# HGRN: inter-tile product reads the f32 state itself, Pool folds the tile decays into the f32 queries, and VectorE's work between heads moves to other slots

**Trace summary.** The page is one execution under the profiler, slowest core; times in us unless marked ns, Lnnn a source line. Parts: engine busy times, 40 slices in busy tenths (PEclk is TensorE's granted clock), DMA queues, the critical chain, the costliest instruction groups (busy, mean ns, idle before and its releaser), DMA issues.

```text
span 1109.2 us, 22152 instructions; the slowest of 8 cores (1095.7 to 1109.2 us)
## 1 busy us (share of the span) xinstructions
PE 910.2 (82%) x5305; PEld 494.9 (45%) x5358; DVE 640.9 (58%) x1444; ACT 539.1 (49%) x1078; POOL 374.9 (34%) x456
## 2 busy tenths in 40 slices
PE   3899988888769886988998888889786688778797
PEld 1346444444335442434455554555443444444343
DVE  3324555655356677357226766667755478788535
ACT  3453555655355453244556564665643454444133
POOL 5011222323222555311103424334342355556500
PEclk9898899999789897999999998999988799899899
DMA  8291222222109424534254345443441754533654
GB/s 206 44 182 30 39 39 39 39 40 39 20 1 163 86 39 78 221 101 168 54 91 97 64 94 117 99 98 65 93 99 46 147 140 111 147 116 100 142 170 169
DMA packets 78806, 106.35 MB, mean 96 GB/s; under 512 B 4731, under 2 KB 63739, under 8 KB 78558
## 3 DMA queue, kind: packets, MB, share of 16 engines
q0 software_dynamic: 16960, 39.85, 23.2%
q1 hardware_dynamic: 61726, 65.08, 18.2%
HBM read 117.78 MB, written 26.98 MB: 131 GB/s over the span
## 4 chain that ended last, share of the span: by engine, by line
PE 52%; DVE 17%; issue 13%; ACT 6%; DMA 5%; POOL 4%; DVEq 2%; POOLq 0%; ACTq 0%; SPq 0%
PE bank L680 22%; PE bank L665 6%; PE bank L726 4%; DMA s_wr<-w_seq 3%; PE bank L775 3%; PE bank L712 2%; DVE s_AC L1623 2%; PE bank L756 2%; PE bank L757 1%; PE bank L476 1%; DVE s_t1t L1503 1%; DMA s_xtH<-x 1%; DVE s_SG L1680 1%; PE bank L743 1%; ACT s_junk L909 1%
## 5 line engine op out<-in xcount | busy, mean ns | idle before, releaser
L680 PE MATMUL bank<-s_xnT,s_wr 128*128 128x384 bf16 (+1 forms) x1889 | 413.1, 367 | 37.6 <-ACT s_v L965 9.5
L680 PEld LDWEIGHTS bank<-s_xnT,s_wr 128*128 128x128 bf16 x1920 | 184.7, 102 | 198.9 <-issue 77.3
L1680 DVE SCALAR_TENSOR_TENSOR s_SG<-s_SG,s_Rt,bank 128x128 f32<-128x128 f32 x128 | 44.2, 346 | 156.0 <-PE bank L757 110.3
L1144 ACT ACTIVATE s_Stt<-s_SG,s_Rt 128x128 f32<-128x128 f32 x120 | 47.7, 397 | 156.9 <-DVE s_SG L1680 155.0
L1935 POOL TENSOR_TENSOR s_SQ<-s_Oh 128x384 bf16<-128x384 f32 (+1 forms) x40 | 38.8, 970 | 159.2 <-ACT s_Oh L1156 150.2
L775 PE MATMUL bank<-s_Stt,s_QMf 128*128 128x128 f32 x240 | 57.4, 323 | 28.9 <-ACT s_Stt L1144 28.7
L1946 POOL TENSOR_TENSOR s_On<-s_Oh,s_ssh 128x384 bf16<-128x384 f32 (+1 forms) x40 | 39.6, 1006 | 107.3 <-ACT s_ssh L1169 87.4
L1888 POOL DMA_DIRECT2D s_wr<-w_seq x60 | 35.5, 592 | 118.2 <-PE bank L680 69.3
L1285 ACT ACTIVATE s_junk<-s_Y 128x512 bf16<-128x512 f32 x34 | 21.4, 630 | 91.2 <-DVE s_Y L1836 45.2
L1926 POOL TENSOR_TENSOR s_QMf<-s_QS,s_A 128x512 f32<-128x512 bf16 (+2 forms) x40 | 44.1, 1114 | 57.5 <-ACT s_Rt L1099 51.2
L991 ACT ACTIVATE s_Cd<-s_CF,s_DECb 128x257 bf16<-128x257 f32 x60 | 30.8, 513 | 59.1 <-DVE s_CF L1451 54.1
(11 more groups left out here) (271 smaller groups left out, 1931.7 us busy)
## 6 DMA issues: line engine op xcount, KB each, us to landing
s_wr<-w_seq POOLq DMA_DIRECT2D x60, 512.0 KB, 5.6
s_Y<-x SPq DMA_DIRECT2D x17, 512.0 KB, 7.0
y<-s_Y SPq DMA_DIRECT2D x17, 512.0 KB, 2.7
s_Sst<-sS SPq DMA_DIRECT2D x16, 512.0 KB, 6.1
sSo<-s_Sst SPq DMA_DIRECT2D x16, 512.0 KB, 3.7
s_Cst<-sC SPq DMA_DIRECT2D x16, 512.0 KB, 4.0
sCo<-s_Cst SPq DMA_DIRECT2D x16, 512.0 KB, 3.2
s_xtO<-x SPq DMA_DIRECT2D x9, 512.0 KB, 3.8
```

Of the source, the lines that this page charges most:

```text
L680: m = e.matmul(banks[b][:, 0:n], lhsT=wr[:, slot, k, :], rhs=xnT[:, k, c0:c0 + n], start=k == 0, stop=k == 7)
L1144: e.activation(func=AF.Copy, out=Stt[i % 2][:], in_=SG[:, h, :], scale=Rt[h % 2][:, i:i + 1]).then_inc(*a_tile.up(p, h, i, "St"))
L1680: e.scalar_tensor_tensor(out=SG[:, h, :], in0=SG[:, h, :], scalar=Rt[h % 2][:, i:i + 1], in1=banks[ringU.of("u", p, h, i)][:, 0:128], op0= ...
```

**Starting point.**

| | before |
|---|---|
| device time, median of 2 runs | 1110.97 us (1108.88 to 1113.06) |
| the profiled execution's own time | 1110.85 us |
| its span in the profile, slowest core | 1109.2 us (cores 1095.7 to 1109.2) |
| granted TensorE clock of the cores | 0.921 to 0.931 of full |
| busy: PE, VectorE, ScalarE, Pool | 910.2, 640.9, 539.1, 374.9 us |
| PE busy in 200:330 (130 us, HGRN of pass 0) | 102.9 us |
| PE busy in 700:800 (100 us, HGRN of pass 1) | 85.8 us |

**Computes.**

```
# q, k, lf (B,H,T,DK); v (B,H,T,DV); S is the state before the chunk
def step(S, inp):
    qc, kc, vc, fc = inp
    b = jnp.cumsum(fc, 2)
    D = jnp.exp(jnp.where(causal, b[:, :, :, None, :] - b[:, :, None, :, :], -jnp.inf))
    A = jnp.einsum('bhtk,bhsk,bhtsk->bhts', qc, kc, D)
    o = jnp.einsum('bhts,bhsv->bhtv', A, vc) + jnp.einsum('bhtk,bhkv->bhtv', qc * jnp.exp(b), S)
    kd = kc * jnp.exp(b[:, :, -1:] - b)
    S_new = jnp.exp(b[:, :, -1])[..., None] * S + jnp.einsum('bhsk,bhsv->bhkv', kd, vc)
    return S_new, o
# outside: logf = log(lb + (1-lb)*sigmoid(f)), k = (1-lb)*sigmoid(-f), q = silu(q); then
# oh = rmsnorm(o, h_norm) * silu(z)
```

**Modification.** The scaling of SG into Stt on ScalarE is gone. The inter-tile product on PE reads SG itself, and Pool multiplies, once for each head, the exponentials by the eight tile decays (`decays`, into QMf) and then the queries by that (`qmodf`, in place). VectorE's work between the tile operations is set out in two new lists of slots; in pass 1 the sample-state updates, two fillers, ScalarE's gates and copies of the sample states and Pool's decays of the sample states move to other slots. A tensor of the size of both Stt stands where they stood.

```diff
-            Stt = [sb("Stt%d" % i, [128, 128], F32, s3) for i in range(2)]
+            sb("gap", [128, 256], F32, s3)
...
         FILL = [[["f0"], ["f1"], ["x0"], ["x1"], ["q0"], ["q1"], ["z0", "c0"], ["z1", "c1"]],
-                [["f0", "f1"], ["f2", "q0"], ["q1", "q2"], ["x0"], ["x1"], ["x2", "c0"], ["z0", "c1"], ["z1", "z2", "c2"]]]
+                [["f0", "f1"], ["f2", "q0"], ["q1", "q2"], ["x0", "x1"], ["x2"], ["z0", "c0"], ["z1", "c1"], ["z2", "c2"]]]
...
                 if not first:
-                    e.wait_ge(*a_tile.at(p, h, i, "St"))
+                    if i > 0:
+                        e.wait_ge(*v_tile.at(p, h, i - 1, "G"))
                     e.wait_ge(*g_chain.at(p, h, "QMf", u))
-                    m = e.matmul(banks[bo][:, oc], lhsT=QMf[h % 2][:, cs], rhs=Stt[i % 2][:], start=False, stop=True)
+                    m = e.matmul(banks[bo][:, oc], lhsT=QMf[h % 2][:, cs], rhs=SG[:, h, :], start=False, stop=True)
...
-                        if p == 1 and h > 0 and s < 2:
-                            hs_update(h - 1, 2 * s)
-                            hs_update(h - 1, 2 * s + 1)
+                        if p == 1 and h > 0 and 0 < s < 3:
+                            hs_update(h - 1, 2 * s - 2)
+                            hs_update(h - 1, 2 * s - 1)
...
-            def state(p, h, i):
-
-                if p == 0 and i == 0:
-                    return
-                e.wait_ge(*a_chain.at(p, h, "Rt"))
-                if i > 0:
-                    e.wait_ge(*v_tile.at(p, h, i - 1, "G"))
-                elif h > 0 or p == 1:
-                    pass
-                if i > 1:
-                    e.wait_ge(*p_tile.at(p, h, i - 2, "o"))
-                elif h > 0:
-                    e.wait_ge(*p_tile.at(p, h - 1, 6 + i, "o"))
-                e.activation(func=AF.Copy, out=Stt[i % 2][:], in_=SG[:, h, :], scale=Rt[h % 2][:, i:i + 1]).then_inc(*a_tile.up(p, h, i, "St"))
...
-                        state(p, h, s)
...
                                 query(p, h + 1, 1)
+                            if nx:
+                                zgate(p, h + 1, 0)
                             if p == 1:
                                 conv_silu(p, h, 0)
-                                if nx:
-                                    hs_state(h, 0)
-                                    hs_state(h, 1)
-                            if nx:
-                                zgate(p, h + 1, 0)
                         elif s == 7:
                             if p == 0:
                                 conv_silu(p, h, 0)
-                            else:
-                                if not nx:
-                                    hs_state(h, 0)
-                                    hs_state(h, 1)
+                            if nx:
+                                zgate(p, h + 1, 1)
+                            if p == 1:
                                 conv_silu(p, h, 1)
-                            if nx:
-                                for u in range(1, nu):
-                                    zgate(p, h + 1, u)
+                                hs_state(h, 0)
+                                hs_state(h, 1)
+                                if nx:
+                                    zgate(p, h + 1, 2)
...
-                if p + i > 0:
-                    e.wait_ge(*a_tile.at(p, h, i, "St"))
...
+            def between0(h, s):
+
+                if s == 0 and h > 0:
+                    squares(0, h - 1, 1)
+                    if h == 1:
+                        fold()
+                elif s == 1 and h < 7:
+                    diag(0, h + 1)
+                elif s == 3 and h < 7:
+                    sums(0, h + 1, 0)
+                    sums(0, h + 1, 1)
+                elif s == 4:
+                    if h < 7:
+                        centre(0, h + 1)
+                    xm(0, h, 0)
+                elif s == 5:
+                    xm(0, h, 1)
+                    if h > 0:
+                        mix(0, h - 1, 0)
+                    squares(0, h, 0)
+                elif s == 6:
+                    if h > 0:
+                        mix(0, h - 1, 1)
+                    if h < 7:
+                        kmod(0, h + 1, 0)
+                        kmod(0, h + 1, 1)
+                elif s == 7 and h < 7:
+                    qmod(0, h + 1, 0)
+                    qmod(0, h + 1, 1)
+
+            def between1(h, s):
+
+                if s == 0 and h > 0:
+                    squares(1, h - 1, 2)
+                    kmod(1, h, 2)
+                    qmod(1, h, 1)
+                    qmod(1, h, 2)
+                elif s == 1 and h > 0:
+                    for q4 in range(2):
+                        hs_add(h - 1, q4)
+                        hs_v(h - 1, q4 + 2)
+                elif s == 2:
+                    if h > 0:
+                        hs_add(h - 1, 2)
+                        hs_add(h - 1, 3)
+                    if h < 7:
+                        diag(1, h + 1)
+                elif s == 3 and h < 7:
+                    for u in range(3):
+                        sums(1, h + 1, u)
+                elif s == 4:
+                    if h < 7:
+                        centre(1, h + 1)
+                    xm(1, h, 0)
+                elif s == 5:
+                    xm(1, h, 1)
+                    if h > 0:
+                        mix(1, h - 1, 0)
+                    hs_mask(h)
+                    xm(1, h, 2)
+                elif s == 6:
+                    if h > 0:
+                        mix(1, h - 1, 1)
+                    if h < 7:
+                        kmod(1, h + 1, 0)
+                        kmod(1, h + 1, 1)
+                    squares(1, h, 0)
+                elif s == 7:
+                    if h > 0:
+                        mix(1, h - 1, 2)
+                    hs_q(h)
+                    if h < 7:
+                        qmod(1, h + 1, 0)
+                    squares(1, h, 1)
+                    hs_v(h, 0)
+                    hs_v(h, 1)
...
                             update(p, h - 1, 7)
                         mask(p, h, s)
-                        if p == 1 and h > 0 and s < 2:
-                            for q4 in (2 * s, 2 * s + 1):
-                                hs_add(h - 1, q4)
-                                if s == 0:
-                                    hs_v(h - 1, q4 + 2)
-                        if s == 0:
-                            if h > 0:
-                                squares(p, h - 1, nu - 1)
-                            if p == 0 and h == 1:
-                                fold()
-                        elif s == 1:
-                            if nx:
-                                diag(p, h + 1)
-                        elif s == 3:
-                            if nx:
-                                for u in range(nu):
-                                    sums(p, h + 1, u)
-                                centre(p, h + 1)
-                        elif s == 4:
-                            for u in range(2):
-                                xm(p, h, u)
-                        elif s == 5:
-                            if p == 1:
-                                xm(p, h, 2)
-                            if p == 1:
-                                hs_mask(h)
-                            if h > 0:
-                                mix(p, h - 1, 0)
-                            squares(p, h, 0)
-                            if nx:
-                                kmod(p, h + 1, 0)
-                        elif s == 6:
-                            if nx:
-                                for u in range(1, nu):
-                                    kmod(p, h + 1, u)
-                                qmod(p, h + 1, 0)
-                            if h > 0:
-                                mix(p, h - 1, 1)
-                            if p == 1 and nx:
-                                qmod(p, h + 1, 1)
-                        elif s == 7:
-                            if p == 1:
-                                hs_q(h)
-                                if h > 0:
-                                    mix(p, h - 1, 2)
-                            if nx:
-                                qmod(p, h + 1, nu - 1)
-                            if p == 1:
-                                hs_v(h, 0)
-                                hs_v(h, 1)
-                                squares(p, h, 1)
+                        if p == 0:
+                            between0(h, s)
+                        else:
+                            between1(h, s)
                 update(p, 7, 7)
                 if p == 1:
                     for q4 in range(2):
@@ -1916,14 +1926,21 @@
             def oh_slot(p, h, u):
                 return (((h * 2 + u) % 2) * 4) if p == 0 else (((h * 3 + u) % 3) * 3)
 
+            def decays(p, h):
+
+                e.wait_ge(*a_chain.at(p, h, "Ep"))
+                e.wait_ge(*a_chain.at(p, h, "Rt"))
```

(23 more changed lines are left out.)

**Estimate beforehand.** PE was taken to run 80 to 90% of the HGRN stages, most of the rest waits in the tile loop. Gains 18 + 6 less 4 for Pool make 20 us: 1110.97 - 20 = about 1091 us, range 1075 to 1106.

**After the run.** The edit saved 3.2% of the run time.

| | before | after |
|---|---|---|
| device time, median | 1112.4 us (10 runs, 1107.56 to 1157.09) | 1076.27 us (11 runs, 1071.7 to 1078.2) |
| ratio to before, 95% interval | | 0.9681 [0.9657, 0.9704] |
| the profiled execution's span, slowest core | 1109.2 us | 1076.3 us |
| granted clock of the cores | 0.921 to 0.931 | 0.924 to 0.932 |

What follows compares the result with a forecast made beforehand.

Steps and rivals of the forecast that it cites:

- of 24.8 us of waits for Stt about 18 would go and the rest turn into waits for SG: HGRN tile loops: PE's 24.8 us of Stt waits lose about 18 us; others become SG waits, above all in last head.
- spreading VectorE's work would return some 6 us: HGRN tile loops: spreading VectorE's lumps, and no Stt wait ahead of the update, return some 6 of 23 us ATsb waits.
- PE's waits ahead of the transposes (for mixB and SQ, 7.5 us in pass 1) would stay: Second HGRN stage, L743: PE's waits for mixB and SQ, 7.5 us, were expected to stay.
- Pool's added product costs 36 us of Pool's time, needed only in the next head, and 4 us of the kernel's: Pool, 1024 columns per head: about 2.2 us, 16 times; 4 us charged for later squares and queries and VectorE held.
- The way to a slower kernel: Pool's chain holds VectorE and so the masks, 2.5 us in each of 14 heads: 1126 us; slower had chance 0.06.

**Why the prediction was right in direction and too small.**

**The forecast** was 1091 us, 20 us faster, from 18 us of PE's waits for the scaled state, 6 us of its waits for the masks, less 4 us for Pool; the range was 1075 to 1106 us. The kernel before took 1112.4 us and the kernel after 1076.27 us, ratio 0.9681 [0.9657, 0.9704]: about 36 us. The time lies 1.3 us inside the range, and that is luck: the likeliest outcome was said to lie within 2% of the kernel before (0.53, against 0.41 for a larger gain), and the sum has neither the interaction nor the clock nor ScalarE's relief that made the gain.

**The main cause of the gain** is that two in-order queues held PE in the same slots, and the change cleared both. A slot is one of the eight tiles of a head. In it VectorE's work for the next head stood ahead of the mask that PE needs, and ScalarE's scaling stood between the state and PE's product, and ahead of ScalarE's gates. Letting PE read the state SG directly, with all slots as before, took 1132.55 us against 1114.93 us: 1.5% slower. The new slots with the scaling kept took 1109.84 us: 0.4% faster. Both together are 3.2% faster. Of the many moves two are enough. The direct read with the centring of VectorE's sums one slot later took 1105.73 us. With VectorE's gating of the head before (mixB) put first in slot 6 as well, it took 1083.1 us, ratio 0.9712 [0.9637, 0.9787], within noise of the whole change.

**That of 24.8 us of waits for Stt about 18 would go and the rest turn into waits for SG**: this step was wrong, although the sum came out on the right side. The waits did vanish, but with the direct read alone PE only reached the next obstacle sooner. In heads 1 to 6 of pass 1 on core 2 its waits for the mask went from 4.1 to 24.9 us, and those for the gating mixB from 2.8 to 12.8 us. A wait in the profile was taken as a price, where it hid another that ended little later.

**That spreading VectorE's work would return some 6 us** was too small, and the wrong kind of number. The waits for ATsb over the whole kernel were 23.0 us before and 22.1 us after, so by the waits nothing was returned. But moving the centring of pass 0 alone back to slot 3 in the kernel after cost some 19 us (1097.61 us).

**That PE's waits ahead of the transposes (for mixB and SQ, 7.5 us in pass 1) would stay** was wrong too: 0.3 us were left, and 11.6 us of waits for the copy XA came in that pass, which the forecast did not have.

**The clock was not in the sum.** In heads 1 to 6 of pass 0, mean of eight cores, PE's busy time for the same products fell from 144.8 to 138.2 us while the granted clock rose from 0.952 to 0.985. With the centring back it was 145.3 us at 0.925. Before, PE stood 0.7 us in slot 3 and 1.5 us in slot 4 of pass 0, and 27 of 48 heads (six heads on eight cores) had a stretch at 1.2 GHz; with the centring back it stood 2.7 us in slot 4, and 45 of 48 had one; in the kernel after it stood 0.7 us, and none had. The Trainium skill, page "TensorE: Matmul & The Clock Gate", section "HAM oscillation — how this bites in real kernels", describes this pattern, a wait (there for a DMA) that comes back in every tile and puts the array back to half clock each time; the trace agrees, with waits for a mask of VectorE in place of the DMA, in 27 of 48 heads before and none after.

**ScalarE's own relief was not priced either.** The prediction saw the scaling stand behind other work, but not other work behind the scaling. A scaling of the same size and pace that nobody read made the kernel after some 19 us slower (1099.0 us): PE then waited 9.6 us in pass 1 for banks that the forget gates free, 5.6 us for the copy of the sample states and 4.0 us for banks that the z gates free.

**That Pool's added product costs 36 us of Pool's time, needed only in the next head, and 4 us of the kernel's**: its size was near (30.3 us, 1895 ns each), in part by luck. The 1114 ns that were taken for one product of 512 columns are the mean of three widths; those of 512 columns took 1343 ns, and twice that is 2.7 us. Pool's products are not free for VectorE (see below), and the price of the added one in the kernel after was not measured by itself. With the direct read and the old slots, leaving it out gave 1125.78 us in place of 1132.55 us, on two chips with ratios of 1.0076 and 1.0152 whose intervals overlap.

**The way to a slower kernel** that was named, Pool's chain holding VectorE and so the masks, 1126 us, was not what happened to the change. The direct read without the slots did come out there (1132.55 us), and its one long stall stood by another mechanism, VectorE's own order ahead of the mask of tile 4: it was as long without Pool's added product (4.17 us of idle time in slot 4, core 2, in both). But Pool can hold VectorE and a mask. With the direct read and the centring moved, one key product in pass 1 took 3.6 to 4.0 us in 36 of 48 heads, and not 0.55 us, because it ended only behind four products of Pool.

**What stays open**: why PE's busy time in pass 1 fell by 2.8 us at a granted clock of 0.924 against 0.941; and what the remaining moves of pass 1 give in time. With them slot 4 has 0.93 us of idle time instead of 1.84 us and no key product is held by Pool (15 of 48 heads with the two moves alone, each of them over 33 us long and the others under 32 us), while slot 5 has a wait of 1.9 us for the copy XA, with a stretch at 1.2 GHz in every head. By the ratios the two kernels can't be told apart.

**What to carry to other kernels.**

When a wait is taken out of a loop over in-order engines, look in the same slots for the instruction that the next engine would wait for, and clear both in one step: either alone may show nothing or a loss. List what each queue holds between the input that arrives and the small operation that PE needs, and put long next-stage work behind the small one, one group to a slot. Price a recurring stall by its idle time and by the busy time of the products behind it, and do not sum waits that share a slot. Where VectorE and Pool both read SBUF, look at when Pool's products start: a short VectorE product on the path can stand behind several of them.

**What the runs showed of the hardware.**

- A long stall of PE can cost clock besides its idle time. With the direct read alone, 8 dense products took 2.57 us behind a stall, where 16 took 2.60 us at full clock. In heads 1 to 6 of pass 1 of that kernel PE's busy time was 184.7 us, against 164.4 us with the slots alone (clock 0.874 and 0.997, means of eight cores), for the same products. PE's idle time was nearly the same, 39.1 and 37.3 us: in the first it stood 4.2 us in slot 4 and 1.8 us in slot 6 of each head, in the second never over 1.8 us in one slot (means).
- VectorE's key product (KM) and scan are slower beside Pool's products. These are their rows in heads 1 to 6 of pass 0 of the kernel before,

```profile
L1623 DVE TENSOR_TENSOR_SCAN s_AC<-s_msk,s_A 128x512 f32<-128x512 bf16 x12 | 14.0, 1211 | 0.3 <-ACT s_A L1086 0.3
...
L1649 DVE SCALAR_TENSOR_TENSOR s_KM<-s_A,s_AC 128x512 bf16<-128x512 f32 x12 | 9.4, 783 | 0.0
```

and of the kernel after:

```profile
L1605 DVE TENSOR_TENSOR_SCAN s_AC<-s_msk,s_A 128x512 f32<-128x512 bf16 x12 | 20.5, 1751 | 0.0
L1631 DVE SCALAR_TENSOR_TENSOR s_KM<-s_A,s_AC 128x512 bf16<-128x512 f32 x12 | 18.5, 1578 | 0.0
```

One KM takes 0.68 us when Pool is still, and 1.65 us when a product of Pool started 0.5 us ahead of it. The scan went from 1211 to 1751 ns beside Pool's normed outputs: one that started 1.03 us behind the start of one of them took 1.99 us, one beside which Pool was still 1.22 us. The Trainium skill, page "SBUF — State Buffer", section "Who interferes with whom", says that a VectorE instruction with two SBUF inputs and a GpSimd instruction that reads SBUF exclude each other, and the later one waits for the earlier one to end. The trace agrees: a KM that starts at 126.52 us ends at 128.17 us, 0.55 us after Pool's product ends at 127.62 us. It can be more than one product: with the direct read and the centring moved, a KM of 384 columns that starts at 630.75 us ends at 634.38 us, 0.42 us after the last of four products that Pool ran back to back, though the first of them started 0.01 us behind it. The two rows hold 15.6 us more of VectorE time than before; how much of that PE waited for was not measured.
